# Hybrid encoder step on one core: 36 gate product tiles of each layer computed in the attention stage instead of the projection stage

**Trace summary.** The page is one execution under the profiler, slowest core; times in us unless marked ns, Lnnn a source line. Parts: engine busy times, 40 slices in busy tenths (PEclk is TensorE's granted clock), DMA queues, the critical chain, the costliest instruction groups (busy, mean ns, idle before and its releaser), DMA issues. The chain is left out here.

```text
span 3202.4 us, 50812 instructions
## 1 busy us (share of the span) xinstructions
PE 2777.0 (87%) x21040; PEld 2119.2 (66%) x21040; DVE 1598.9 (50%) x2127; ACT 893.5 (28%) x1537; POOL 112.2 (4%) x260
## 2 busy tenths in 40 slices
PE   6989999999978788599788999998998788886995
PEld 5767677677755556478576767766776566555784
DVE  5624345444147677554365444444431656766543
ACT  3122222222234454311131222222221434443111
POOL 0000000000001111000000000000000101110000
PEclk9999999999988888799899999999999767987998
DMA  5467786677321111344344778775762211113434
GB/s 198 147 233 273 257 294 232 226 240 250 120 76 33 38 44 31 130 149 139 108 171 172 269 261 288 264 241 202 248 218 84 69 36 42 32 31 133 161 124 171
DMA packets 315349, 515.21 MB, mean 161 GB/s; under 512 B 40192, under 2 KB 110976, under 8 KB 315136
## 3 DMA queue, kind: packets, MB, share of 16 engines
q1 hardware_dynamic: 315136, 512.17, 47.4%
HBM read 431.86 MB, written 80.22 MB: 160 GB/s over the span
## 5 line engine op out<-in xcount | busy, mean ns | idle before, releaser
L335 PE MATMUL A_acc<-A_w_hi,A_ht_hi 128*128 128x512 f32 x1728 | 721.3, 417 | 41.4 <-DVE A_w_lo L543 19.8
L335 PE MATMUL A_acc<-A_w_lo,A_ht_hi 128*128 128x512 f32 x1728 | 684.4, 396 | 0.0
L335 PE MATMUL A_acc<-A_w_hi,A_ht_lo 128*128 128x512 f32 x1728 | 684.3, 396 | 0.0
L335 PEld LDWEIGHTS A_acc<-A_w_hi,A_ht_hi 128*128 128x128 f32 x1728 | 331.5, 192 | 138.4 <-issue 27.0
L335 PEld LDWEIGHTS A_acc<-A_w_hi,A_ht_lo 128*128 128x128 f32 x1728 | 330.3, 191 | 73.7
L335 PEld LDWEIGHTS A_acc<-A_w_lo,A_ht_hi 128*128 128x128 f32 x1728 | 331.9, 192 | 57.6
L558 DVE STREAM_TRANSPOSE A_kt<-A_kt 128x2048 f32<-128x2048 f32 x128 | 293.1, 2302 | 87.1 <-DMA A_kt<-in_cache_da_k 75.4
L829 PEld LDWEIGHTS B_ov<-B_nat_v,B_wt 128*128 128x128 f32 x1728 | 243.7, 224 | 88.0 <-issue 65.8
L808 PE MATMUL B_sc<-B_kt,B_qt 64*128 64x512 f32 (+3 forms) x768 | 255.9, 630 | 50.7 <-ACT B_ew L869 33.8
L829 PE MATMUL B_ov<-B_nat_v,B_wt 128*128 128x64 f32 (+1 forms) x1728 | 266.6, 315 | 13.6 <-ACT B_wt L853 7.9
L441 ACT ACTIVATE A_stage<-A_acc 128x512 f32<-128x512 f32 x180 | 107.1, 595 | 415.8 <-PE A_acc L335 280.8
(11 more groups left out here) (133 smaller groups left out, 3214.3 us busy)
## 6 DMA issues: line engine op xcount, KB each, us to landing
A_kt<-in_cache_da_k SPq DMA_DIRECT2D x64, 1024.0 KB, 11.1
A_v<-in_cache_da_v SPq DMA_DIRECT2D x64, 1024.0 KB, 6.0
A_kt<-in_cache_sb_k SPq DMA_DIRECT2D x64, 1024.0 KB, 11.4
A_v<-in_cache_sb_v SPq DMA_DIRECT2D x64, 1024.0 KB, 5.7
A_w_raw<-in_w_in SPq DMA_DIRECT2D x96, 512.0 KB, 4.6
tmp_gates<-A_stage SPq DMA_DIRECT2D x72, 256.0 KB, 4.6
D_gate<-tmp_gates SPq DMA_DIRECT2D x72, 256.0 KB, 3.6
D_w_raw<-in_w_merge SPq DMA_DIRECT2D x32, 512.0 KB, 5.9
```

The source lines that it names most:

```text
L335: last = nc.tensor.matmul(acc[:, n % 2, :], h[:, k, rows], w[:, slot, cols], start=(k == 0 and j == 0), stop=(k == KC - 1 and j == 2))
```

**Starting point.**

| what | value |
|---|---|
| median of 3 runs | 3205.1 us (3204.2 to 3208.45) |
| the profiled execution: its span | 3202.4 us |
| PE busy | 2777.0 us (87%) |
| DVE busy | 1598.9 us (50%) |
| ACT busy | 893.5 us (28%) |
| DMA, mean over the span | 161 GB/s |
| mean granted TensorE clock | 0.917 |

**Task.**

```python
def mixer_layer(x, q_pos, past, norm_w, w_in, lam_qk, subln_w, w_proj_da, w_proj_sb, w_out, lam_init):
    h = rms_norm(x, norm_w)
    u = h @ w_in                                        # 1024 -> 6144 columns
    qd, kd, vd, gd, qs, ks, vs, gs, ga, gb = jnp.split(u, IN_SPLITS, axis=-1)
    ...                                                 # rotary on qd, kd
    if past is None:                                    # prompt: 8 blocks of 128 rows
        o_da = sweep_self(diff_attn_block, qd, kd, vd, q_pos, lam)
        o_sb = sweep_self(sb_attn_block, qs, ks, vs, q_pos)
    else:                                               # samples: the cache, then the new frames
        o_da = diff_attn_block(qd, kd_all, vd_all, q_pos, k_pos, lam)
        o_sb = sb_attn_block(qs, ks_all, vs_all, q_pos, k_pos)
    y_da = rms_norm(o_da, subln_w) * (1.0 - lam_init) * jax.nn.silu(gd)
    y_sb = o_sb * jax.nn.silu(gs)
    merged = jax.nn.sigmoid(ga) * (y_da @ w_proj_da) + jax.nn.sigmoid(gb) * (y_sb @ w_proj_sb)
    return x + merged @ w_out, (kd, vd, ks, vs)
```

**Patch.** The gate blocks `ga0` to `gb1` leave the projection, which now makes 72 tiles. The sample items are planned every 3.14 (differential) and 3.45 tiles (stick-breaking) instead of 4.6 and 6.2, with shorter distances inside an item; the new keys' part of an item's values is summed last instead of first, and the softmax statistics get two buffers. The normalized input (`ht_hi`, `ht_lo`) and the weight buffers are allocated around both stages and stay through the attention. There each of the 4 heads computes one gate block: its 9 tiles are cut into 36 quarters of 6 matmuls, which `attention_steps` places between the steps of the attention. The tiles share one PSUM bank (`acc`), which ScalarE empties into one of 8 staging buffers, as sigmoid or, while Exp is in use, as a copy with the sigmoid later. The weights of the next block are split during the last tile of the one before.

```diff
+NBLK_A = 8
...
-    starts = [17.4 + 4.6 * s for s in range(DEC_BATCH)]
-    starts += [starts[-1] + 4.6 + 6.2 * s for s in range(DEC_BATCH)]
-    for n in range(NBLK * NT):
+    starts = [17.5 + 3.14 * s for s in range(DEC_BATCH)]
+    starts += [starts[-1] + 3.14 + 3.45 * s for s in range(DEC_BATCH)]
+    for n in range(NBLK_A * NT):
         for p in range(WP):
             at(n + p / WP, "mm", n, p)
...
-        length, lag, gap = (4.6, 1.6, 0.6) if da else (6.2, 2.5, 0.8)
+        lag, gap = (1.15, 0.37) if da else (1.6, 0.48)
...
+            r = (k + 1) % PVR
...
+NFILL = (NBLK - NBLK_A) * NT * WP // NC
+FILL_TILES = NFILL // WP
+FILLS = [3, 3, 3, 3, 3, 3, 3, 1, 2, 2, 1, 1, 1, 1, 1, 1]
+GSLOTS = 8
...
+    def settle():
+        while owed:
+            i = owed.pop()
+            steps.append(("evac", i, sigmoids))
...
+    def fills(k):
+        nonlocal fill
+        for _ in range(k):
+            if fill == NFILL:
+                return
+            settle() if fill % WP == 0 else None
+            i, p = fill // WP, fill % WP
+            steps.append(("mm", i, p))
+            if i == FILL_TILES - 1 and p < WP - 1:
+                steps.append(("split", p + 1))
+            if p == WP - 1:
+                owed.append(i)
+            fill += 1
...
     for n in range(ITEMS):
+        k = FILLS[n]
...
         add("weights", n)
         if n + 1 < ITEMS:
             for m in range(2):
                 scores(n + 1, m)
                 add("functions", n + 1, m)
+                if sigmoids:
+                    sigs(1)
+                if k >= 2 - m:
+                    fills(1)
+                    k -= 1
         if n:
             values(n - 1)
-        merged([(rounds, "prob_t", n, u, j) for u in range(1 if n < NP_T else 2) for j in range((n % NP_T + 4) // 4)])
+        fills(k)
+        for u in range(1 if n < NP_T else 2):
+            for j in range((n % NP_T + 4) // 4):
+                rounds("prob_t", n, u, j)
+    fills(1)
     values(ITEMS - 1)
+    fills(NFILL - fill)
...
+                        if kind == "mm":
+                            _, i, p = step
+                            m = tile_of(h, i)
...
+                            if p == 0 and m:
+
+                                pe.wait_ge(S["acc_free"], m)
...
+                        elif kind == "evac":
+                            _, i, direct = step
+                            m = tile_of(h, i)
+                            act.wait_ge(S["mm_done"], m + 1)
+                            if m >= GSLOTS:
+                                act.wait_ge(g_sems[m % GSLOTS], 16 * (m // GSLOTS))
+                            nc.scalar.activation(stage[:, m % GSLOTS, :], acc[:, :], ACT.Sigmoid if direct else ACT.Copy)\
+                                .then_inc(S["acc_free"], 1)
```

More of the change, by code:

```diff
@@ L108, in project_plan @@
         at(i - 0.90, "take", i)
-    for n in range(NBLK * WP):
+    for n in range((NBLK_A + 1) * WP):
         b, p = n // WP, n % WP
@@ L135, in project_plan @@
         if not da:
-            at(base + 1.1, "scan", s)
+            at(base + 0.9, "scan", s)
         first = base + lag
[L138 to L142, removed]
+        for k in range(PVR):
+            r = (k + 1) % PVR
+            at(first + k * gap, "prob_t", s, r)
+            at(first + k * gap + 0.15, "prob_take", s, r)
+            at(first + k * gap + 0.34, "values", s, r)
+        end = first + (PVR - 1) * gap + 0.34
         at(end + 0.10, "scale", s)
-        at(end + 0.25, "select", s)
-        at(end + 0.35, "out", s)
-        at(end + 0.55, "store_o", s)
+        at(end + 0.20, "select", s)
+        at(end + 0.30, "out", s)
+        at(end + 0.40, "store_o", s)
         if s == 0:
@@ L179, in phase_project @@
         stored, free = [S["st0"], S["st1"]], [S["free0"], S["free1"]]
[L180 to L184, removed]
+        ht_hi, ht_lo, w_raw, w_hi, w_lo = (shared[k] for k in ("ht_hi", "ht_lo", "w_raw", "w_hi", "w_lo"))
         stage = sbuf("A_stage", [P, 2, BLK])
@@ L282, in _ @@
                         else:
-                            before = n * PVR + r - 2 if r > 2 else (n - 1) * PVR + r + 2
+                            before = n * PVR + r - 3 if r > 2 else (n - 1) * PVR + r + 1
                             sp.wait_ge(S["pv_done"], before + 1)
@@ L617, with sigs @@
 MASKS = 3 * P + DEC_SEQ
+NFILL = (NBLK - NBLK_A) * NT * WP // NC
+FILL_TILES = NFILL // WP
+FILLS = [3, 3, 3, 3, 3, 3, 3, 1, 2, 2, 1, 1, 1, 1, 1, 1]
+GSLOTS = 8
 def attention_steps():
     steps, r = [], 0
+    fill, owed, raw, sigmoids = 0, [], [], False
     def add(*step):
+        nonlocal sigmoids
         steps.append(step)
+        if step[0] == "functions" and step[1] == NP_T:
+            sigmoids = True
+        settle()
+    def settle():
[3 more added lines that the diff above has]
+            if sigmoids:
+                steps.append(("store_g", i, sigmoids))
+            else:
+                raw.append(i)
+    def fills(k):
[11 more added lines that the diff above has]
+            fill += 1
+    def sigs(k):
+        for _ in range(min(k, len(raw))):
+            i = raw.pop(0)
+            steps.append(("sig", i))
+            steps.append(("store_g", i, False))
     def rounds(kind, *what):
@@ L633, in rounds @@
         r += 1
[L635 to L642, removed]
     def slice_in(a):
-        return [(rounds, "slice_t", a, which, half) for which in range(2) for half in range(2)]
+        for which in range(2):
+            for half in range(2):
+                rounds("slice_t", a, which, half)
+            fills(1)
     def scores(n, m):
@@ L686, in phase_attention @@
                  "qk_done", "max_ready", "s_free", "weights_ready", "pv_done", "o_ready", "dve_step",
[L687 removed]
+                 "nat_q", "nat_k", "nat_v0", "nat_v1", "ost0", "ost1", "ost2", "ost3",
+                 "w_raw0", "w_raw1", "w_hi_done", "w_lo_done", "w_used", "mm_done", "acc_free", "sig_done"]
+        names += [f"gst{k}" for k in range(GSLOTS)]
         S = {n: scope.enter_context(nc.semaphore(f"B{l}_{n}")) for n in names}
+        ht_hi, ht_lo, w_raw, w_hi, w_lo = (shared[k] for k in ("ht_hi", "ht_lo", "w_raw", "w_hi", "w_lo"))
+        stage = sbuf("B_stage", [P, GSLOTS, BLK])
+        acc = psum("B_acc", [P, BLK])
+        w_sems, g_sems = [S["w_raw0"], S["w_raw1"]], [S[f"gst{k}"] for k in range(GSLOTS)]
+        W0 = (NBLK_A + 1) * WP
+        NW = NBLK * WP - W0
+        RAW = [step[1] for step in STEPS if step[0] == "sig"]
         nat = [sbuf("B_nat_q", [P, NP_T, P]), sbuf("B_nat_k", [P, NP_T, P])]
@@ L748, in body @@
                         kind = step[0]
-                        if kind == "scores" and step[1:] == (0, 0):
+                        if kind == "split" and not last:
+                            k = (h - 1) * WP + step[1]
+                            if k + 2 < NW:
+                                sp.wait_ge(S["w_lo_done"], k + 1)
+                                load_w(k + 2)
+                        elif kind == "store_g":
+                            i, direct = step[1:]
+                            m = tile_of(h, i)
+                            t = TILES[m % NT]
+                            if direct:
+                                sp.wait_ge(S["acc_free"], m + 1)
+                            else:
+                                sp.wait_ge(S["sig_done"], (h - 1) * len(RAW) + RAW.index(i) + 1)
+                            sp.dma_start(dram["gates"][m // NT][t * P:(t + 1) * P, :], stage[:, m % GSLOTS, :]).then_inc(g_sems[m % GSLOTS], 16)
+                        elif kind == "scores" and step[1:] == (0, 0):
                             turned(sp, h, last_slice[0])
@@ L775, in _ @@
                     sp.wait_ge(S[f"ost{s}"], 16 * (NC + 1) * ITEMS // 4)
+                for s in range(GSLOTS):
+                    sp.wait_ge(g_sems[s], 16 * len(range(s, NC * FILL_TILES, GSLOTS)))
             @block.tensor
@@ L791, in _ @@
                         kind, r = step[0], step[-1]
-                        if kind == "slice_t":
+                        if kind == "mm":
+                            _, i, p = step
+                            m = tile_of(h, i)
+                            blk, i = m // NT, m % NT
+                            rows = slice(TILES[i] * P, (TILES[i] + 1) * P)
+                            if i == 0 and blk > 0:
+                                pe.wait_ge(S["w_lo_done"], (blk - 1) * WP + p + 1)
+                            if p == 0 and m:
+                                pe.wait_ge(S["acc_free"], m)
+                            slot = ((NBLK_A + blk) * WP + p) % WSLOTS
+                            for kk in range(2):
+                                k, cols = 2 * p + kk, slice(kk * BLK, (kk + 1) * BLK)
+                                for j, (hx, w) in enumerate(((ht_hi, w_hi), (ht_hi, w_lo), (ht_lo, w_hi))):
+                                    last = nc.tensor.matmul(acc[:, :], hx[:, k, rows], w[:, slot, cols],
```

(39 more changed lines are left out.)

81 lines of the change are left out of this document (47 added, 34 removed).

**After the run.** New time over old: 1.043, so slower.

The changed kernel takes 3344.1 us (median of 4 runs, 3336.7 to 3352.0) against 3206.3 us of the kernel before on the same chip: 1.043 times as long, with an interval of 1.041 to 1.045. The prediction was 3085 us, faster.

What follows compares the result with a forecast made beforehand. TensorE was taken to bound projection and attention, less tightly in the attention. 3205 - 90 (idle time filled) - 65 (clock) + 35 (projection's DMA) = 3085 us, with 3010 to 3150 us in 8 cases of 10.

Steps and rivals of the forecast that it cites:

- a quarter is 1.38 us and the tiles are 199 us per layer: Projection products: six matmuls take 1.38 us, a tile 5.5 us, 36 tiles 199 us per layer; moving them nets zero.
- The charge for the projection's DMA: Projection: 259 GB/s mean, near the densest 289 GB/s; single-buffered keys sometimes hold up scores, costing 35 us for both layers.
- the attention's idle time would be filled for 90 us: Attention: quarters fill 90 of 167 us PE idle time, limited by fixed places and the one PSUM bank.
- the 65 us for the clock: Attention: fewer gaps raise TensorE's granted clock; at the projection's 0.97 that saves 107 us, of which 65 taken.
- The rival named in the forecast: Projection: sample items cannot be packed, DMA stays at 220 GB/s, 827 us instead of 702, kernel 3300 us; slower given 0.08.

**Why the prediction was wrong.**

The kernel became slower because the two stages did not share the 36 tiles as forecast: each projection gave back only 120 of the 199 us of products taken out of it, and the attention grew by 195 and 182 us for them. Over both layers that is 377 us more against 239 us less. The main causes: the cached attention's items, packed closer, waited for their values (packing alone cost each projection 75 and 78 us), and the quarters in the attention stood where they broke up pairs of products that had run at the same time (70 us of the kernel came back when they were moved behind the pairs). The miss against the forecast splits almost evenly: about 63 us in each projection (782 us, where the sum implied some 719), and 73 and 61 us in the two attentions (615 and 620 us, where it implied some 542 and 559).

- **That a quarter is 1.38 us and the tiles are 199 us per layer** was read in the projection and holds there. In the attention the same products were busy for 250.8 and 255.0 us. Part of this costs nothing, as a matmul's shown end (0.40 us) reaches past the start of the next one (0.23 us later); part is stretches at the lower clock, such as the one at the end of this document.
- **The charge for the projection's DMA was too small: 35 us for both layers, where packing alone costs 75 us in the first and 78 us in the second.** With the items packed and no tile moved, the projections took 977 and 979 us instead of 902 and 901, and the kernel 3364.5 us. I compared means, 259 GB/s wanted against 289 GB/s seen, and took the difference for slack. The transfers are not spread evenly: the keys have one buffer, the next item's are fetched in one burst once an item's scores are out, and that item's values are wanted while the burst runs. In the first layer TensorE stood 43.4 us for the values of differential items, while DMA moved 234 GB/s as a mean. With half of the values loaded, the projections took 724 and 735 us instead of 782, and with half of the keys too 716 us; that the burst of keys is what makes the values late is argued from the order of the transfers and not shown by a run of its own. I had not listed at all the 24.0 us in which turned weights wait for VectorE's scan and product; this wait stayed (24.7 us) when half of the values and keys were left out.
- **That the attention's idle time would be filled for 90 us failed, mostly by the placement.** With the 65 us for the clock the attention was to gain 155 us; it gained 21 (398 us of products for 377 us). I read 167 us of idle time as room for quarters wherever they stand. The change puts 9 quarters per head between the two score products of a block. These use half of the array each and run together when nothing stands between them: four matmuls took 1.98 us with a quarter behind them, and all eight of a pair took 2.12 us without one. Putting these quarters behind the pair gave back 70 us of the kernel. The Trainium skill states it under "Key Properties" of the page "TensorEngine Tiling (Array Packing)": different tiles of the array can run their matmuls in parallel. The trace agrees, with 2.12 us for eight against 1.98 us for four, and it shows what such a pair loses to a product placed inside it. With the pairs kept and the gaps used as well the attention gained 107 of the 155 us. What holds the other 48 us was not separated; in the first attention of that kernel TensorE waited 24.7 us for ScalarE's copies of the turned weights and 23.5 us for the one PSUM bank to be emptied (14.1 us in the change), a wait for which the forecast had held back part of the idle time.
- **In the stick-breaking half the quarters missed the gaps.** TensorE waits between the two groups of turned weights of a block, and the change's quarter stands before the first group; this gap stayed (22.9 us in total and 2.8 us at most in the first attention, against 37.0 us in total before). Moving the quarter into the gap gave 18 us, and 21 us with the pairs kept (3273.9 to 3252.8 us). That is a small part: the wait was still 24.7 us with the quarters in it, and why is open.
- **The clock came, but the broken pairs took up a good part of what it gave.** The attention's granted clock rose from 0.85 and 0.79 to 0.91, as forecast in its direction, and the products that turn the weights and weigh the values were busy for 57 us less over both layers. The score products were not: they were busy for 277.9 us, against 255.9 us before at the lower clock and 184.1 us with pairs kept and gaps used. In all TensorE's busy time in the attention grew by 217 and 200 us for 199 us of products.
- **The step that was missing is that the gain does not grow with the number of tiles.** Moved tiles squeeze the projection, where fewer products cover the items' waits, and crowd the attention. With 18 tiles per layer, pairs kept and gaps filled, the projections gave back 94 and 99 us of 99 and the attention took 26 and 12 us: 3057.0 us, a gain of 154 us against the kernel before, more than I had forecast for 36. The same 18 tiles placed as in the change: 3173.1 us. Twenty-seven tiles: 3202.5 us. Nine tiles: 3168.8 us, with projections that gave back only 22 and 18 of 50 us, so the projection's part is not a matter of the number alone.

The rival named in the forecast, items that cannot be packed and a slower kernel at 3300 us, was the nearer one in its time, but partly by luck. It had each projection losing 125 us, where each lost 79, and the attention gaining 155 us, where it gained 21; the two errors pull in opposite directions.

**What to carry to other kernels.**

Idle time of an in-order engine is not room wherever filler is put: here the places decided over 116 us of the kernel with the same 18 tiles. Filler never goes between two small products that share the array, and even in a gap it may save less than its length. Before work is moved out of a stage in which transfers hide, look at the transfers' bursts and buffers, not at their mean rate, and move it in steps: here the first 18 tiles gained 154 us, and the next 18, with pairs kept and gaps used too, cost 196 us.

**What the runs showed of the hardware.**

With a single matmul in each quarter, 33 us of work per layer, the attention was 99 and 93 us longer than over the same steps without quarters, at a granted clock of 0.78 against 0.81. In the first layer the score products, whose pairs the quarters break, were busy for 41 us more of it (169.6 against 128.8 us), and TensorE waited 18.4 us for the one PSUM bank; the rest was not separated.

In the change, TensorE ran at half speed for some 6 us soon after a wait of 2.4 us for ScalarE: the granted clock is 0.50 from 799.98 to 806.00 us and 1.00 from 806.50 to 807.80 us, and the quarters' matmuls begin every 0.43 us, then every 0.23 us, the spacings of the 1.2 and the 2.4 GHz level:

```profile
798.23 0.70 PE L907 MATMUL B_sc<-B_kt,B_qt 64*128 64x256 f32 x2 [2.40 <-ACT B_ew L990]
...
799.98 0.63 PE L885 MATMUL B_acc<-AB_w_hi,AB_ht_hi 128*128 128x512 f32 x1
800.41 0.63 PE L885 MATMUL B_acc<-AB_w_lo,AB_ht_hi 128*128 128x512 f32 x1
...
806.49 0.39 PE L885 MATMUL B_acc<-AB_w_lo,AB_ht_hi 128*128 128x512 f32 x1
806.72 0.39 PE L885 MATMUL B_acc<-AB_w_hi,AB_ht_lo 128*128 128x512 f32 x1
```
